# Mixer steps: score minimum ahead of the gate products, exponentials ahead of both tanh, and a look-ahead norm moved

## The diff under test

In VectorE's program, `score_max` of step fo now stands ahead of `merge` (the two gated products) of step fo - 1, where it stood behind it. In ScalarE's program the first gate's tanh, which stood ahead of the exponentials, now stands behind them, just ahead of the second gate's tanh. The fourth look-ahead norm of tile t + 3, until now the last VectorE work of iteration t, is done in step 0 of the next iteration, behind `post_gain` of the last block (there it reads `norm(t + 2, 3)`, since t has grown by one).

```diff
@@ ScalarE's program, mixer steps
                 if t == 0 and fo in SQUARES_2:
                     pre_square(2, SQUARES_2[fo])
-                if t >= 0:
-                    gate(t, fo, 0)
                 if t == 0:
                     fuse(fo)
                 if 0 < a < NT and fo > 0:
                     exps(a, fo)
                 if t >= 0:
+                    gate(t, fo, 0)
                     gate(t, fo, 1)
@@ VectorE's program, mixer steps
             for fo in range(8):
+                if a < NT and (t >= 0 or fo > 0):
+                    score_max(a, fo)
                 if t >= 0 and fo > 0:
                     merge(t, fo - 1)
-                if a < NT and (t >= 0 or fo > 0):
-                    score_max(a, fo)
                 if fo == 0 and t > 0:
                     post_gain(t - 1, 3)
+                if fo == 0 and 0 < t <= NT - 3:
+                    norm(t + 2, 3)
@@ VectorE's program, the four blocks behind the steps
                     mlp_norm(t, b - 3)
-                if 0 <= t < NT - 3 and b == 3:
-                    norm(t + 3, 3)
```

## The program it belongs to

```python
h = _rmsnorm(x, g_mix_pre[l])
proj = jnp.einsum('bsd,de->bse', h, w_in[l]) + b_in[l]
u_pool, q, k, v, gates = jnp.split(proj, IN_SPLITS, axis=-1)
y_pool = _multiscale_pool(u_pool, w_pool[l], pool_scale[l])      # window sums of 2, 4, 8, 16 tokens
...
y_attn = _sliding_window_sink_attention(                         # 8 query heads, window 128, softmax with a sink
    q.reshape(B, S, N_KV_HEADS, GROUP, HEAD_DIM), k, v, attn_sinks[l])
g = jax.nn.sigmoid(gates.astype(jnp.float32)).astype(x.dtype)
g_pool, g_attn = g[..., :D_MODEL], g[..., D_MODEL:]
merged = (g_pool * jnp.einsum('bsc,cd->bsd', y_pool, w_branch_pool[l])
          + g_attn * jnp.einsum('bsc,cd->bsd', y_attn, w_branch_attn[l]))
mix = jnp.einsum('bsd,de->bse', merged, w_out[l])
x = x + _rmsnorm(mix, g_mix_post[l])
h2 = _rmsnorm(x, g_mlp_pre[l])
ff = jnp.einsum('bsf,fd->bsd',
                jnp.square(jax.nn.relu(jnp.einsum('bsd,df->bsf', h2, w_up[l]))), w_down[l])
x = x + _rmsnorm(ff, g_mlp_post[l])
```

## Baseline

| | before |
|---|---|
| time, median of 3 runs | 1649.64 us |
| profiled execution, its own span (slowest core, core 1) | 1646.6 us |
| TensorE busy, whole span | 1566.2 us (95%) |
| VectorE / ScalarE / GpSimd busy | 689.5 / 549.1 / 536.6 us |
| TensorE busy in the stretch 250 to 320 us (mixer) | 68.91 of 70.00 us |
| VectorE / ScalarE / GpSimd busy in the same stretch | 45.40 / 36.44 / 48.08 us |
| TensorE busy in the stretch 660 to 1640 us (MLP) | 968.84 of 980.00 us |
| granted TensorE clock, 115 to 1640 us | 1.00 of full speed |

### Its profile

How to read it: one execution, slowest core, us unless ns; L and a number is a source line. 1 busy time by engine, 2 the same in 40 slices (tenths; PEclk the granted TensorE clock), 3 DMA queues, 4 the chain that set the end, 5 groups by cost and what they waited for, 6 DMA issues and landing times.

```text
span 1646.6 us, 25223 instructions; the slowest of 8 cores (1638.4 to 1646.6 us)
## 1 busy us (share of the span) xinstructions
PE 1566.2 (95%) x7928; PEld 719.6 (44%) x7928; DVE 689.5 (42%) x1113; ACT 549.1 (33%) x1334; POOL 536.6 (33%) x688
## 2 busy tenths in 40 slices
PE   3679999999999999899999999999999999999998
PEld 2334444444444444344444444444444444444443
DVE  3447566767576757535304223133042141230321
ACT  3346554544554545333203113022032131230320
POOL 2456566667676757321020020110200201102001
PEclk9789999999999999999999999999999999999999
DMA  7395555655656643476512021130120210301101
GB/s 186 87 178 125 142 145 157 151 154 131 164 141 153 124 102 92 167 205 222 168 70 59 16 75 39 39 90 1 64 65 10 72 48 27 102 1 51 52 1 65
DMA packets 103009, 162.23 MB, mean 99 GB/s; under 512 B 64096, under 2 KB 64096, under 8 KB 101856
## 3 DMA queue, kind: packets, MB, share of 16 engines
q1 hardware_dynamic: 100128, 132.81, 26.4%
q0 software_dynamic: 2752, 27.79, 10.0%
HBM read 125.45 MB, written 65.01 MB: 116 GB/s over the span
## 4 chain that ended last, share of the span: by engine, by line
PE 81%; DMA 5%; issue 4%; POOL 3%; DVE 3%; SPq 2%; ACT 2%; DVEq 0%; POOLq 0%; ACTq 0%
PE ps L668 13%; PE pb L562 9%; PE pa L688 7%; PE pv L668 7%; PE pt L668 7%; PE pa L689 7%; PE pb L689 6%; PE pb L688 6%; PE pa L577 5%; DMA xres<-x 4%; PE pb L470 3%; PE pa L591 2%; PE pa L592 2%; PE ps L499 2%; POOL ptmp L1174 1%
## 5 line engine op out<-in xcount | busy, mean ns | idle before, releaser
L1137 POOL TENSOR_SCALAR stats<-stats 128x1 f32<-128x1 f32 x127 | 33.4, 263 | 808.0 <-ACT tmp L862 694.3
L1108 DVE TENSOR_TENSOR act<-rl 128x512 bf16<-128x512 f32 x256 | 190.2, 747 | 220.6 <-ACT rl L847 219.5
L562 PE MATMUL pb<-hT,wmix 128*128 128x512 bf16 x1024 | 242.7, 381 | 7.6 <-ACT gt L728 6.6
L668 PE MATMUL ps<-h2T,wup 128*128 128x512 bf16 x1024 | 231.5, 379 | 0.0
L688 PE MATMUL pa<-wdn,act 128*128 128x512 bf16 x512 | 194.0, 379 | 0.0
L689 PE MATMUL pa<-wdn,act 128*128 128x512 bf16 x512 | 194.0, 379 | 0.0
L688 PE MATMUL pb<-wdn,act 128*128 128x512 bf16 x480 | 181.9, 379 | 0.0
L689 PE MATMUL pb<-wdn,act 128*128 128x512 bf16 x480 | 181.9, 379 | 0.0
L668 PEld LDWEIGHTS ps<-h2T,wup 128*128 128x128 bf16 x1024 | 100.2, 98 | 120.8
L562 PEld LDWEIGHTS pb<-hT,wmix 128*128 128x128 bf16 x1024 | 93.4, 98 | 115.5 <-issue 22.5
L728 ACT ACTIVATE gt<-pb,bug 128x512 f32<-128x512 f32 x128 | 88.4, 699 | 108.1 <-PE pb L562 102.1
(11 more groups left out here) (166 smaller groups left out, 2189.8 us busy)
## 6 DMA issues: line engine op xcount, KB each, us to landing
xres<-x SPq DMA_DIRECT2D x36, 512.0 KB, 5.3
x_d<-xres SPq DMA_DIRECT2D x32, 512.0 KB, 3.3
xb<-x_d SPq DMA_DIRECT2D x32, 512.0 KB, 3.2
y<-xb SPq DMA_DIRECT2D x31, 512.0 KB, 2.6
xin<-x SPq DMA_DIRECT2D x28, 512.0 KB, 4.6
h_d<-h2b SPq DMA_DIRECT2D x32, 256.0 KB, 2.9
s_wup<-w_up POOLq DMA_DIRECT2D x16, 512.0 KB, 6.2
s_wdn<-w_down POOLq DMA_DIRECT2D x16, 512.0 KB, 6.1
```

The costliest lines, as they stand in the source:

```text
L562: m = pe.matmul(bank[2 + i], lhsT=wmix[:, fo, c0:c0 + 128], rhs=hT[:, t % 3, k, :], start=k == 0, stop=k == 7)
L668: m = pe.matmul(bank[4 + j % 4], lhsT=wup[:, j, k, :], rhs=h2T[:, t % 2, k, :], start=k == 0, stop=k == 7)
L1108: ve.tensor_tensor(out=act[:, j, :], in0=r, in1=r, op=ALU.mult).then_inc(*inc("act", t, j))
```

## On the chip

Change in run time: +1.2%.

The changed kernel takes 1669.37 us (median) against 1650.10 us for the kernel before, measured alongside. The ratio is 1.0122, with a 95% interval of 1.0106 to 1.0138: slower by 1.2%, about 20 us. Some executions of both kernels were disturbed and ran far longer; the ratios leave them out. The profiled execution has a span of 1668.7 us (its slowest core is core 4).

What follows compares the result with a forecast made beforehand. The prediction took TensorE to bound the mixer, busy for 68.91 of 70 us. Its sum was 1649.6 + 7 (swap) - 1 (moved norm) = 1656 us, with a range of 1646 to 1664.

Steps and rivals of the forecast that it cites:

- the count of places: Mixer phase: the swap was charged a net loss of 1.2 us in each of six iterations, about 7 us.
- 0.3 us return in the next step: Step after the delayed transposes: 0.3 us of the delay comes back, as TensorE waited there as well.
- These transposes come about 1.5 us later, and the chain has no slack: Chain from step 0's gated products through GpSimd's sum to the normalized probabilities: no slack, TensorE's transposes about 1.5 us later.
- The branch product's wait of some 0.8 us: Step 1: TensorE's branch product needs the first gated product of step 0 and would wait some 0.8 us.
- The wait of the score product for the exponentials, 4.1 us: Steps 1 and 2: TensorE's largest wait, 4.1 us over five iterations, which the change should remove.
- The 1 us that the moved norm was to bring: First minimum and post-norm product freed by 1 us, but the residual awaits its DMA: some 0.2 us an iteration, 1 us in all.
- 7 - 1 = 6 us: Whole kernel: about 7 us lost by the swap over six iterations, less 1 us gained by the moved norm.

## Afterwards

### Why the prediction was wrong

The prediction was 1656 us, with a range of 1646 to 1664; the kernel took 1669.4 us. The direction was right. The loss came to 20 us where 6 were forecast.

The mixer phase runs 8 iterations (0 to 7), one for each tile, of 8 steps each and four blocks behind them.

**The main cause.** On VectorE the score minimum, 1.6 us, now runs ahead of the two gated products, and the products are what TensorE and GpSimd wait for. With that swap alone the kernel took 1673.4 us; with the swap undone and the rest of the change kept it took 1648.8 us, a ratio of 1.0000 (0.9976 to 1.0025) to the kernel before.

**The step that failed: the count of places.** The prediction charged the swap in six iterations and said nothing of iteration 0. There TensorE also multiplies `w_pool` into the branch weights, and this fold writes PSUM bank 0 right behind the first gate product. The bank's reader is the gated product that the minimum now delays. Each of 7 folds waited 0.70 to 0.85 us, and they came 7.33 us apart instead of 6.39. With the old order put back in iteration 0 alone, the ratio fell from 1.0122 to 1.0084, 6.3 us of 1650, and the iteration's steps from 58.0 to 51.6 us.

**The second step that failed: "0.3 us return in the next step".** The prediction let the delay of step 1 be partly absorbed in step 2. But the swap acts in step 2 again: there the minimum of step 2 holds up the gated products of step 1. GpSimd's sum behind them started 2.64 us after the normalized probabilities instead of 2.03, and TensorE's next wait for the probabilities was 0.80 us instead of 0.19. With the old order in step 2 alone the ratio was 1.0093, 4.8 us less, or 0.8 us an iteration; the traces of the eight cores give 0.6. So 0.6 to 0.8 us an iteration were lost where 0.3 were to come back.

**A cost that the prediction left out: the clock.** In and behind some of the waits of 2 to 3.6 us TensorE's granted clock fell to 1.2 GHz, half its speed, for 3.4 us at a time. In iteration 3 the transposes waited 2.91 us, and the eight products behind them took 3.03 us instead of 1.89. On the slowest core the waits of the mixer phase grew by 16.1 us, from 13.8 to 29.9, and its three stretches at half clock cost 4.6 us more, an estimate from TensorE's busy time in them. With the old order in step 1 alone the stretches fell from 20 to 3 on the eight cores, so they came mostly with the long waits of that step.

**The term that was sized well.** "These transposes come about 1.5 us later, and the chain has no slack": the time from the residual to the gated products grew by 1.52 us, and from there to the normalized probabilities it was 6.19 and 6.20 us. The branch product's wait of some 0.8 us was there too, 0.77 us in iteration 2, and in iteration 1, where the residual's load came late, it reached 3.63 us. With the old order in step 1 alone 9.2 us returned, 1.5 us in each of six iterations. That this is the same 1.5 is partly luck: by the traces 1.7 us an iteration returned, of which 0.6 us is the clock.

**The gains.** The wait of the score product for the exponentials, 4.1 us, did go, as said, and came back with the old order in step 1 alone, where the kernel was 9 us faster all the same. It paid nothing of its own, because TensorE waited longer further on, for the normalized probabilities. The 1 us that the moved norm was to bring was not seen: with the old order on VectorE the change made no difference, within some 4 us. The later first tanh did shorten iteration 0 by 0.6 us, as TensorE waits there for ScalarE's copy of the folded weights, 0.9 us instead of 1.5.

The three parts add up: 6.3 (iteration 0), 9.2 (step 1) and 4.8 us (step 2) are 20.3 us, against 20.1 us by the ratio of the whole. Each part is known only to some 4 to 6 us, so that they meet so closely is luck; the traces of the eight cores give 6.4, 10.2 and 3.4 us. With all three undone the ratio was 0.9987 (0.9973 to 1.0001). The prediction had 7 - 1 = 6 us for the same sum.

The Trainium skill, "PSUM — Partial Sum Buffer", section "Engine vs sequencer instructions", says that the queues of ScalarE, VectorE and GpSimd are strict FIFO. The trace agrees: in iteration 0 of the changed kernel the branch products that the gated products read had ended by 128.5 us, yet VectorE started the gated products only behind the minimum, at 130.88 us.

### What to carry to other kernels

When two pieces of work swap places on an engine that runs in order, list every reader of the piece that becomes later: the PSUM bank that another engine writes next, in every iteration, also the first one with its extra work, and the other engines' chains behind it. A wait that the profile shows on the bounding engine is a price only if what comes next on that engine would not wait instead. Where one step's delay seems to be absorbed by the next, look whether the same swap acts in that next step as well. And where a change makes TensorE wait for 2 or 3 us in one piece, read its granted clock behind the wait: here 4 of the 20 us were lost there.

### What the runs showed that was not expected

GpSimd and VectorE both take longer where certain of their instructions meet. In the changed kernel GpSimd's window sum took 1.07 us at 307.84, and 2.05 us at 315.19, where VectorE was on the norm's product from 314.41 to 316.32:

```profile
307.84 1.07 POOL L1173 TENSOR_TENSOR ptmp<-up 128x527 f32<-128x527 f32 x1
...
313.97 1.27 POOL L1195 TENSOR_TENSOR merged<-gt 128x512 bf16<-128x512 f32 x1 [0.58 <-DVE gt L933]
...
314.41 1.91 DVE L952 SCALAR_TENSOR_TENSOR h2b<-xres,stats,gpre 128x1024 bf16<-128x1024 f32 x1
...
315.19 2.05 POOL L1173 TENSOR_TENSOR ptmp<-up 128x527 f32<-128x527 f32 x1
```

On all eight cores, from 200 us on, each of the 48 window sums of this kind that started beside this product took over 2 us; the other 144 took 1.05 to 1.07 us.

The VectorE product grew too, from 1.30 us in the same place of the kernel before (303.38) to 1.91 us. It is not the window sum that did it, as the kernel before has that sum beside it too, at 2.05 us (303.55). The difference is the gated sum of GpSimd, under way when the product starts: it had 0.83 us to go in the changed kernel and 0.22 us before. All 80 such products of the changed kernel with 0.82 to 0.84 us of overlap took 1.91 to 1.93 us, and those of the kernel before with 0.21 to 0.23 us took 1.29 to 1.31.

The Trainium skill, "SBUF — State Buffer", section "Who interferes with whom", says that VectorE and GpSimd share one pair of SBUF ports under an exclusive lock. These durations agree with that; no run here took one of the two instructions away. The longer window sum is not what made the changed kernel slower, as the kernel before has it as well.
